# The small matmuls of a hybrid encoder's head loop, grouped differently on TensorE

## The diff under test

Only PE's list is written anew. A block's scores, the outputs of the block two before, and the turned probabilities of the block one before now stand in one group in one tick, tau 12 + 4b. So scores and outputs come one tick later than before, and turned probabilities stay. The first and the second go of turned values both stand at tau 9, and the third behind the first scores, at tau 12. The turned statistics of a unit come one tick later. In the linear attention the state products, the outputs and the next prelude of a block stand in one group in its second tick: the state products one tick later, the prelude one tick earlier. No wait is added to the code or taken from it, and VectorE, ScalarE, GpSimd and SyncE keep their lists.

```diff
+                def scores(b):
+                    if b == 0:
+                        pe.wait_ge(qk_ready, 2 * u + 3)
+                    if b >= 2:
+                        pe.wait_ge(max_done, 10 * u + b)
...
+                def turned(b):
+                    pe.wait_ge(exp_done, 10 * u + b + 2)
+                    if b == 0:
+                        pe.wait_ge(vn_ready, 3 * u + 4)
+                    else:
+                        pe.wait_ge(prt_read, 10 * u + b + 1)
...
+                def combined(b):
+                    pe.wait_ge(prt_read, 10 * u + b + 2)
+                    if b >= 1:
+                        pe.wait_ge(o_read, 10 * u + b + 1)
...
-                if tau in (9, 10, 14):
-                    i = (9, 10, 14).index(tau)
+                if tau == T_BLOCK + 1:
+                    scores(0)
+                for i in {9: (0, 1), T_BLOCK + 1: (2,)}.get(tau, ()):
                     if i == 0:
...
-                b, at_ = divmod(tau - T_BLOCK, BSTEP)
-                if at_ == 0 and 0 <= b < BLK:
...
-                if at_ == 1 and 1 <= b <= BLK:
...
-                b, at_ = divmod(tau - T_BLOCK - 8, BSTEP)
-                if at_ == 0 and 0 <= b < BLK:
...
+                b, at_ = divmod(tau - T_BLOCK - 1, BSTEP)
+                if at_ == 0 and 1 <= b < BLK + 2:
+                    if b < BLK:
+                        scores(b)
                     if b >= 2:
+                        combined(b - 2)
+                    if b <= BLK:
+                        turned(b - 1)
-                if tau == T_STAT and g < 2:
+                if tau == T_STAT + 1 and g < 2:
...
-                if at_ == 0:
+                if at_ == 1:
                     if j < NT - 1:
                         pe.wait_ge(kdn_ready, 9 * h + j + 2)
...
-                if at_ == 1:
                     pe.wait_ge(a_ready, 10 * h + j + 2)
...
-                if at_ == 2 and j + 1 < NT:
-                    prelude(j + 1)
+                    if j + 1 < NT:
+                        prelude(j + 1)
```

More of the change, by code:

```diff
@@ L1195, in unit_steps @@
                 kz, qz, vz = (z[:, (3 * (g % 2)) + i, :] for i in range(3))
+                def scores(b):
[3 more added lines that the diff above has]
+                        pe.wait_ge(max_done, 10 * u + b)
+                    kk = keys(kz, g, b)
+                    w = window(g, b)
+                    nk = P if w is None else w[2] - w[1]
+                    q0 = block_at(g, b)
+                    nc.tensor.matmul(bank[3 + b % 2][:, 0:nk], qz[:, q0:q0 + P], kk,
+                                     start=True, stop=True).then_inc(scores_done, 1)
+                def turned(b):
[4 more added lines that the diff above has]
+                        pe.wait_ge(prt_read, 10 * u + b + 1)
+                    for i, (m, c0) in enumerate(pieces(g, b)):
+                        mm = nc.tensor.transpose(bank[5][:, i * P:i * P + P], pr[:, b % 2, c0:c0 + P], ident[:])
+                    mm.then_inc(prt_done, 1)
+                def combined(b):
+                    pe.wait_ge(prt_read, 10 * u + b + 2)
+                    if b >= 1:
+                        pe.wait_ge(o_read, 10 * u + b + 1)
+                    pc = pieces(g, b)
+                    for i, (m, c0) in enumerate(pc):
+                        mm = nc.tensor.matmul(bank[6][:, 0:P], ar[:, 2, m * P:m * P + P],
+                                              prt[:, b % 2, i * P:i * P + P], start=i == 0, stop=i == len(pc) - 1)
+                    mm.then_inc(pv_done, 1)
                 if tau == -9:
@@ L1218, in unit_steps @@
                     mm.then_inc(vt_done, 1)
-                b, at_ = divmod(tau - T_BLOCK, BSTEP)
-                if at_ == 0 and 0 <= b < BLK:
-                    if b == 0:
-                        pe.wait_ge(qk_ready, 2 * u + 3)
+                b, at_ = divmod(tau - T_BLOCK - 1, BSTEP)
+                if at_ == 0 and 1 <= b < BLK + 2:
+                    if b < BLK:
+                        scores(b)
                     if b >= 2:
[L1224 to L1230, removed]
-                if at_ == 1 and 1 <= b <= BLK:
[L1232 to L1240, removed]
-                b, at_ = divmod(tau - T_BLOCK - 8, BSTEP)
-                if at_ == 0 and 0 <= b < BLK:
[L1243 to L1250, removed]
-                if tau == T_STAT and g < 2:
+                        combined(b - 2)
+                    if b <= BLK:
+                        turned(b - 1)
+                if tau == T_STAT + 1 and g < 2:
                     pe.wait_ge(exp_done, 10 * u + 11)
```

## The program it belongs to

```python
h = rms_norm(x, norm_mix_g)
z = h @ w_in                     # all projections: q, k, v, gates, low-rank decays
# branch A, 4 heads: gated linear attention in both directions, in chunks
o_a = rms_norm(o_f + o_b, gla_norm_g) * silu(gg)
# branch B, 3 groups (window, dilation) of 4 heads: dilated windows over keys
s = einsum(qb, kb) * Dh ** -0.5 - slopes * dilation * dist      # masked
lse = logsumexp(s);  o = einsum(exp(s - lse), vb)               # combined over groups by lse
...
merged = sigmoid(gate_a) * (o_a @ w_branch_a) + sigmoid(gate_b) * (o_att @ w_branch_b)
x = x + merged @ w_out           # then an MLP of 4096 and a gated projection
```

## Baseline

| what | value |
|---|---|
| time, median of 3 runs | 2573.09 us |
| time of the profiled execution | 2573.2 us |
| its span | 2571.7 us |
| PE busy in the span | 2544.0 us (99%) |
| PEld busy | 2321.4 us (90%) |
| DVE busy | 1520.3 us (59%) |
| ACT busy | 1066.8 us (41%) |
| granted TensorE clock | 1.00 |

### Its profile

The page is one execution under the profiler, slowest core; times in us unless marked ns, Lnnn a source line. Parts: engine busy times, 40 slices in busy tenths (PEclk is TensorE's granted clock), DMA queues, the critical chain, the costliest instruction groups (busy, mean ns, idle before and its releaser), DMA issues.

```text
span 2571.7 us, 40372 instructions
## 1 busy us (share of the span) xinstructions
PE 2544.0 (99%) x15483; PEld 2321.4 (90%) x15483; DVE 1520.3 (59%) x2254; ACT 1066.8 (41%) x1731; POOL 246.3 (10%) x405
## 2 busy tenths in 40 slices
PE   7999999999999999999999999999999999999999
PEld 6889888898888988889888888899999999999887
DVE  5545454563554644546443354987888867677843
ACT  5554245442444434444343244633333333333622
POOL 4001000100001000010010011011111300000000
PEclk9999999999999999999999999999999999999999
DMA  3122121221212212122162233244434862542022
GB/s 118 34 26 76 44 75 26 35 75 37 73 34 35 75 46 65 34 35 75 60 243 98 100 111 124 70 149 135 147 126 138 301 213 91 168 148 82 25 64 68
DMA packets 196583, 236.41 MB, mean 92 GB/s; under 512 B 13896, under 2 KB 167056, under 8 KB 196400
## 3 DMA queue, kind: packets, MB, share of 16 engines
q0 software_dynamic: 34576, 138.78, 17.1%
q1 hardware_dynamic: 160768, 95.05, 13.1%
q10 hardware_dynamic: 1056, 0.14, 0.0%
HBM read 168.73 MB, written 65.02 MB: 91 GB/s over the span
## 4 chain that ended last, share of the span: by engine, by line
PE 92%; DVE 4%; issue 2%; DMA 1%; ACT 1%; SPq 0%; POOL 0%; DVEq 0%; ACTq 0%
PE banks L1124 17%; PE banks L1126 17%; PE banks L1125 17%; PE banks L1520 5%; PE banks L1522 5%; PE banks L1521 5%; PE banks L1451 4%; PE banks L1449 4%; PE banks L1450 4%; PE banks L1248 2%; PE banks L1354 1%; PE banks L1353 1%; PE banks L1355 1%; PE banks L1229 1%; PE banks L1327 1%
## 5 line engine op out<-in xcount | busy, mean ns | idle before, releaser
L1124 PE MATMUL banks<-act_hi,w_hi 128*128 128x512 f32 (+1 forms) x2208 | 823.1, 373 | 0.9 <-DVE w_lo L2169 0.8
L1126 PE MATMUL banks<-act_hi,w_lo 128*128 128x512 f32 (+1 forms) x2208 | 783.6, 355 | 0.0
L1125 PE MATMUL banks<-act_lo,w_hi 128*128 128x512 f32 (+1 forms) x2208 | 782.2, 354 | 0.0
L1126 PEld LDWEIGHTS banks<-act_hi,w_lo 128*128 128x128 f32 x2208 | 416.5, 189 | 60.1
L1124 PEld LDWEIGHTS banks<-act_hi,w_hi 128*128 128x128 f32 x2208 | 417.6, 189 | 54.0 <-DVE w_lo L2169 1.8
L1125 PEld LDWEIGHTS banks<-act_lo,w_hi 128*128 128x128 f32 x2208 | 418.3, 189 | 49.3
L1520 PE MATMUL banks<-op,ring 128*128 128x320 f32 x896 | 277.3, 309 | 2.8 <-issue 2.1
L1521 PE MATMUL banks<-op,ring 128*128 128x320 f32 x896 | 276.9, 309 | 0.0
L1522 PE MATMUL banks<-op,ring 128*128 128x320 f32 x896 | 276.9, 309 | 0.0
L1827 ACT ACTIVATE work<-banks 128x512 f32<-128x512 f32 (+4 forms) x204 | 101.3, 503 | 292.9 <-PE banks L1126 292.9
L2169 DVE TENSOR_TENSOR w_lo<-w_raw,w_hi 128x1024 fp32r<-128x1024 f32 x110 | 130.6, 1187 | 78.1 <-ACT w_hi L1607 75.8
(11 more groups left out here) (368 smaller groups left out, 4681.5 us busy)
## 6 DMA issues: line engine op xcount, KB each, us to landing
w_raw<-in_w_in_dram SPq DMA_DIRECT2D x76, 512.0 KB
operand_scratch<-work POOLq DMA_DIRECT2D x112, 320.0 KB, 2.7
op_f<-operand_scratch POOLq DMA_DIRECT2D x28, 1280.0 KB, 6.5
w_raw<-in_w_mlp_dram SPq DMA_DIRECT2D x48, 512.0 KB, 5.5
work<-gate_scratch POOLq DMA_DIRECT2D x16, 640.0 KB, 5.4
gate_scratch<-work POOLq DMA_DIRECT2D x15, 640.0 KB, 3.3
raw<-in_w_mlp_dram SPq DMA_DIRECT2D x16, 512.0 KB, 5.7
work<-weight_scratch POOLq DMA_DIRECT2D x12, 640.0 KB, 5.8
```

Source lines behind the costliest of these rows:

```text
L1124: nc.tensor.matmul(out, wh, rh, start=first and k == 0, stop=False, skip_group_check=True)
L1125: nc.tensor.matmul(out, wh, rl, start=False, stop=False, skip_group_check=True)
L1126: mm = nc.tensor.matmul(out, wl, rh, start=False, stop=k == kt - 1, skip_group_check=True)
```

## Measured

About level: a run takes 0.29% more time than it did.

| | before | after |
|---|---|---|
| median of 12 runs each, same chip | 2572.77 us | 2579.65 us |
| ratio, with its 95% interval | | 1.0029 [1.0020, 1.0037] |
| time of the profiled execution | 2573.2 us | 2578.96 us |
| its span | 2571.7 us | 2577.2 us |

The account below looks back on a forecast made before the run. The prediction took PE's own queue as the bound (TensorE busy 2544.0 of 2571.7 us). Its terms, 13.9 - 3.7 - 1.4 - 2.1 = +6.7 us on 2573.2, gave 2579.9 us, range 2574 to 2587.

Parts of the forecast that it names:

- the likeliest case: Whole kernel: the sum of the five terms, +6.7 us to 2579.9 us, 0.3% longer; chance 0.8.
- the wait that it hangs on: Before the third turn of values: PE waits for VectorE's first copy 12 times, about 1.05 us each.
- Term 3: Third turn of values, two ticks earlier: new wait for VectorE's copy, 1.16 us a unit, 13.9 us added.
- Term 2: First scores of each unit, a tick later: wait for VectorE's product goes, 0.31 us a unit, 3.7 us saved.
- Term 4: Outputs of block 7, a tick later: wait for VectorE's read of block 6's output goes, 1.4 us saved.
- Term 1: Small matmul groups between PE's slab ticks: 212 go at 0.01 us each, 2.1 us saved.
- The rival of 0.05 a group: PE's slab stream: each break costs 0.05 us, so 212 groups save 10.6, in all 2571.4 us; chance 0.08.
- Term 5: Turned probabilities, their copies and the linear attention's masks lose slack but should not make PE wait: 0 us.

Follow-up runs that it names:

- the three places of the go: Changed kernel with the third go of turned values at tau 12 (as changed), 13 or 14: 2579.65, 2570.63 and 2566.26 us.
- the separate bank: Changed kernel with all three goes of turned values in one group at tau 9, the third into bank 7: 2566.02 us.
- the tick alone: Kernel before, ungrouped, with scores, outputs, turned probabilities and turned statistics one tick later on PE, and the first low-rank product too: 2567.81 us.
- the change without its new wait: Changed kernel with the third go of turned values back at tau 14, two ticks behind the first scores: 2566.26 us.

## Looking back

### Why the prediction was right

The forecast was 2579.9 us and the likeliest case came true, with the wait that it hangs on.

**Term 3, the third turn (+13.9).** Right in mechanism and place: 12 waits, for the first copy, behind norm and split. The loop gives 13.1. The working held to 0.05 us (start at 90.51 forecast, 90.46 seen); what was too large is the refill, 0.11 forecast and 0.05 by the timeline of the first unit (1.08 less the 90.46 - 89.10 - 0.33 = 1.03 of standing). The row of waits has 10.8 in place of the 12.6 forecast, because it counts from the modelled end of the scores (89.10 + 0.49) and not from where the next matmul could have started. That the copy, and nothing about the group, sets the price is shown by the three places of the go, by the split moved behind the copies and by the separate bank.

**Term 2, the first scores (-3.7).** Gone, as forecast, and a little smaller. Between the same two slab matmuls, eight ticks apart around the start of a unit, the kernel with the tick alone takes 0.27 to 0.31 us less than the kernel before in the eight units of groups 0 and 1, and 0.20 to 0.23 in the four of group 2: 3.2 in all.

**Term 4, the outputs of block 7 (-1.4).** Here the mechanism held, but I counted half of the places, and the wait did not go everywhere. The kernel before has this row on the weight load as well:

```profile
PEld banks L1248 <- issue: 3.4, 8, 0.4
```

Eight times, two a head, before the outputs of block 7 in groups 0 and 1. The four waits that rows 3 name on PE are those of group 1; I took them for those of group 0, the place of rows 7, where the gap on PE is too short for the view and the wait shows on the weight load alone. Group 1 of the first head, before and in the changed kernel (L2314 is the read there, L1207 are the scores, L1228 the outputs):

```profile
171.17 0.39 DVE L2302 COPY work<-banks 128x128 f32<-128x128 f32 x1
...
171.67 0.52 PEld L1248 LDWEIGHTS banks<-prt,work 128*128 128x128 f32 x4 [0.43 <-issue]
171.70 0.68 PE L1248 MATMUL banks<-prt,work 128*128 128x128 f32 x4 [0.28 <-DVE work L2302]
```

```profile
172.52 0.39 DVE L2314 COPY work<-banks 128x128 f32<-128x128 f32 x1
172.72 0.38 PE L1207 MATMUL banks<-work 128*128 128x128 f32 x2
173.03 0.52 PEld L1228 LDWEIGHTS banks<-prt,work 128*128 128x128 f32 x4
173.06 0.68 PE L1228 MATMUL banks<-prt,work 128*128 128x128 f32 x4
```

In the changed kernel, too, the weights are loaded only 0.12 us after the read has ended (172.91 to 173.03; before, 171.56 to 171.67). The outputs start 0.34 us after the scores, where it is 0.23 one block earlier (170.06 to 170.29): in group 1 the wait is shorter and not gone. Between slab matmuls eight ticks apart, as in term 2, the tick alone saves 0.28 to 0.34 us at each of the eight places: 2.5 in all, beyond my end of 1.5. Terms 2 and 4 together are then 5.7, where the loop gives 5.2; the wait of 0.3 us for a weight split at 359 us is part of the difference.

**Term 1, the groups (-2.1).** The two readings, 0.008 and 0.009 us a group, give 1.7 to 1.9 for 212; I took 0.01. The rival of 0.05 a group would have saved 3.6 us where the linear attention alone was grouped; 0.6 were seen (4 x 0.14), so it falls. In the changed kernel the weights of the first scores begin to load at 88.87, just as the slab matmul ahead of them starts. The Trainium skill (TensorE: Matmul & The Clock Gate, "Step-by-step: what each phase is for") says that PE pulls the loading of weights ahead of matmuls in flight when the row groups don't conflict or the load goes to the background weight buffer. The trace agrees that the load runs beside the matmul ahead of it; which of the two conditions holds here no run shows.

**Term 5, the slack (0).** Right. No wait of PE for an exponential, a copy of turned probabilities or a mask appears. But the cover got thinner: the smallest distance from the end of an exponential to its turn is 0.65 us where it was 0.74, and from the copy to the outputs 0.26 where it was 0.38. Four of the 120 distances from copy to outputs are now under the 0.36 us of a tick of 256 columns, where none was before.

**The sum.** 13.1 - 3.2 - 2.5 - 1.8 = +5.6, against +6.0 in the loop and +6.9 in the medians; the forecast was +6.7. The terms erred by up to 1.1 us and partly against one another, so that 2579.9 came within 0.3 us of the median is in part luck. The sign and the one wait that sets it are not.

### What to carry to other kernels

Grouping small work on a full engine is priced in two parts: the breaks that go, which here were worth 0.008 to 0.009 us each, and the instructions that come earlier for it, each of which must be held against the queue of the engine that feeds it or frees its buffer. Of 212 groups that went, the 12 that put one two-matmul step in front of its copy cost seven times what all the rest of the merging gained; a separate bank, a reordered split or the old place for that one step gives the gain back. Where instructions move by a tick, look first for waits of a fraction of a tick: here these, and not the breaks, held three quarters of the 7.1 us that the change without its new wait gains.

### What the runs showed that I had not expected

A wait on PE costs more than the gap that the profile shows before the matmul: 0.38 us against 0.20 with the go at tau 13, 1.09 (13.1 / 12) against 0.90 (10.8 / 12) at tau 12. The idle time before the weight load, 0.64 (7.7 / 12) and 1.17 (14.0 / 12), is more than the price, so here the two rows bound it from both sides. The kernel before with the go at tau 12 agrees: 0.77 (9.2 / 12) between 0.61 (7.3 / 12) and 1.04 (12.5 / 12). And a wait can show on the weight load alone, put down to "issue", as four of the eight before the outputs of block 7 did.
